# Two blocks of a float32 model joined into one program, with loads, sums, norms and groups in another order

**Trace summary.** The page is one execution under the profiler, slowest core; times in us unless marked ns, Lnnn a source line. Parts: engine busy times, 40 slices in busy tenths (PEclk is TensorE's granted clock), DMA queues, the critical chain, the costliest instruction groups (busy, mean ns, idle before and its releaser), DMA issues. The chain is left out here.

```text
span 2124.1 us, 25898 instructions
## 1 busy us (share of the span) xinstructions
PE 1958.1 (92%) x10102; PEld 1188.8 (56%) x10102; DVE 802.6 (38%) x1957; ACT 447.0 (21%) x1212; POOL 433.2 (20%) x465
## 2 busy tenths in 40 slices
PE   7999897999996999897989993999999989999997
PEld 4566555555553566555445551546579544556973
DVE  1734435211113734436211112145554333455534
ACT  3333211111112333210111110122311112232011
POOL 1101311344331101311333331000330000023100
PEclk9999897999998999897999997999999999999999
DMA  5121066999925121065999953211020021101100
GB/s 212 35 82 40 1 268 241 420 398 365 375 93 215 48 82 41 0 267 193 417 396 381 395 224 114 113 75 70 30 80 1 32 89 68 52 30 70 41 1 40
DMA packets 52824, 323.65 MB, mean 152 GB/s; under 512 B 20876, under 2 KB 22188, under 8 KB 29920
## 3 DMA queue, kind: packets, MB, share of 16 engines
q1 hardware_dynamic: 33344, 292.55, 34.8%
q0 software_dynamic: 19360, 29.45, 3.8%
HBM read 404.47 MB, written 30.93 MB: 205 GB/s over the span
## 5 line engine op out<-in xcount | busy, mean ns | idle before, releaser
L931 PE MATMUL b_bank<-b_arena,b_nat 128*64 128x256 f32 x3008 | 344.3, 382 | 3.6 <-DVE b_nat L1413 2.7
L561 PE MATMUL b_bank<-b_arena 128*128 128x512 f32 (+2 forms) x768 | 308.0, 556 | 2.2 <-issue 2.2
L931 PEld LDWEIGHTS b_bank<-b_arena,b_nat 128*64 128x64 f32 x3008 | 218.9, 138 | 152.6 <-issue 59.7
L1413 DVE TENSOR_TENSOR b_nat<-b_bank,b_prm 128x512 f32<-128x512 f32 x94 | 65.0, 692 | 436.3 <-PE b_bank L913 269.1
L2177 PE MATMUL b_bank<-b_actT,b_ring 128*128 128x512 f32 x512 | 224.0, 594 | 0.0
L561 PEld LDWEIGHTS b_bank<-b_arena 128*128 128x128 f32 x768 | 145.2, 194 | 136.4 <-issue 106.5
L949 PE MATMUL b_bank<-b_arena,b_ebuf 128*64 128x512 f32 x752 | 185.0, 613 | 1.9 <-ACT b_ebuf L1252 1.9
L2163 PE MATMUL b_bank<-b_ring,b_actT 128*128 128x384 f32 (+1 forms) x512 | 174.3, 498 | 5.9 <-DVE b_actT L3025 5.9
L2177 PEld LDWEIGHTS b_bank<-b_actT,b_ring 128*128 128x128 f32 x512 | 96.0, 190 | 114.9 <-issue 113.8
L1385 POOL DMA_INDIRECT y_rows<-b_va,b_rows_ix x94 | 95.5, 1016 | 312.0 <-ACT b_va L1260 302.7
L2163 PEld LDWEIGHTS b_bank<-b_ring,b_actT 128*128 128x128 f32 x512 | 97.6, 194 | 75.2 <-issue 29.7
(11 more groups left out here) (364 smaller groups left out, 2599.6 us busy)
## 6 DMA issues: line engine op xcount, KB each, us to landing
b_arena<-in_w SPq DMA_DIRECT2D x64, 2048.0 KB, 15.0
b_arena<-in_w SPq DMA_DIRECT2D x64, 1024.0 KB, 16.9
b_ring<-in_w_t SPq DMA_DIRECT2D x8, 2048.0 KB, 8.0
b_arena<-in_w SPq DMA_DIRECT2D x8, 1536.0 KB, 10.9
b_ring<-in_w_n2b SPq DMA_DIRECT2D x6, 1536.0 KB, 6.8
b_arena<-in_w_out SPq DMA_DIRECT2D x4, 2048.0 KB, 7.9
b_arena<-y_rows SPq DMA_DIRECT2D x8, 1024.0 KB, 7.9
b_ring<-in_w_out SPq DMA_DIRECT2D x4, 2048.0 KB, 7.8
```

The lines of the kernel that those rows point to most:

```text
L561: ins = pe.matmul(bank[:, 0:width], actT[:, k, tok(i)], w[:, k, :], start=k == 0, stop=k == KD - 1)
L931: ins = pe.matmul(psum[2 + b % 2][f * CAP:(f + 1) * CAP, 0:256], xgT[:, b % 2, k % 4, k // 4, :], w[:, k, f, :], start=k == 0, stop=k == K ...
L1413: return dve.tensor_tensor(out, a, b, op)
```

**Starting point.**

- time, median of 3: 2124.95 us (2124.57 to 2124.98)
- the profiled execution's own time: 2125.96 us
- its span: 2124.1 us
- PE busy: 1958.1 us, 92% of the span
- DVE busy: 802.6 us, 38%
- ACT busy: 447.0 us, 21%
- POOL busy: 433.2 us, 20%

**Task.**

```python
def first_block(x, ...):
    for l in range(DEPTH):
        h = rms_norm(x, attn_norm[l])
        proj = h @ w_in[l]
        ...
        hm = jax.nn.sigmoid(mo) * hm.reshape(B, S, M_WIDTH)
        ha = mla_mixer(cq, ckv, krope, cos, sin, ...)
        hc = chunk_spatial_gating(jax.nn.gelu(cu), jax.nn.gelu(cv), ...)
        y = jnp.concatenate([head_rms_norm(hm, ...), head_rms_norm(ha, ...), head_rms_norm(hc, ...)], axis=-1)
        x = x + y @ w_out[l]
        x = x + hier_moe(rms_norm(x, ffn_norm[l]), w_group[l], b_group[l], w_expert[l], b_expert[l],
                         w1[l], w3[l], w2[l])
    return x
```

**Modification.**

- The two blocks become one program. They share `x`, four of the constants, `ones`, `half`, the eight banks and one set of semaphores; the counts of block two start where those of block one end. The program that cleared semaphores is gone.
- At the start the tiles of `x` are asked for first, each with a semaphore of its own, and the constants are split in two. The sine and cosine tables are made after the first transposes.
- In layer 1 of block one the first two weights (`w_a`, `w_384[0]`), and at the end of block one the first three weights of block two, are asked for once the 42nd product of the experts is out, ahead of the loads of `y_rows`.
- The adds of the experts' results stand at the head of the next layer: tile i is added, then tile i-1 is normed. Block two's first transpose waits for one tile.
- In the second half of attention the recurrent groups (`m_scores`, `m_out`, their norms) come earlier and the `c` groups later.

```diff
-    use += [("wsT", 0)] + attend(9) + scores(1) + [("mout", 0)] + attend(10) + [("c", 0)]
-    use += attend(11) + scores(2) + [("mout", 1)] + attend(12) + [("c", 1)] + attend(13) + scores(3) + [("mout", 2)]
-    use += attend(14) + [("c", 2)] + attend(15) + [("c", 3), ("mout", 3), ("csg", 0)] + attend(16)
-    use += [("csg", 1)] + attend(17)
+    use += [("wsT", 0)] + attend(9) + scores(1) + [("mout", 0)] + attend(10) + scores(2) + [("mout", 1)]
+    use += attend(11) + [("c", 0)] + attend(12) + scores(3) + [("mout", 2)] + attend(13) + [("c", 1), ("mout", 3)]
+    use += attend(14) + [("c", 2), ("csg", 0)] + attend(15) + [("csg", 1), ("c", 3)] + attend(16) + attend(17)
...
# sync, block one
-            sp.dma_start(cn[:, :], A["consts"][:, 0:CN["lvl"]]).then_inc(*did("const", 16))
+            for i in range(T):
+                sp.dma_start(x[:, i, :], A["x"][tok(i), :]).then_inc(sg.sem(f"y_in{i}"), 16)
+                if i == 0:
+                    sp.dma_start(cn[:, :], A["consts"][:, 0:4 * P]).then_inc(*did("const", 16))
+            sp.dma_start(cd[:, :], A["consts"][:, 4 * P:CN["lvl"]]).then_inc(*did("const", 16))
...
-            for i in range(T):
-                sp.dma_start(x[:, i, :], A["x"][tok(i), :]).then_inc(*did("x_in", 16))
...
-                if l:
-                    sp.wait_ge(sg.sem("moe_y"), NB * (l - 1) + 42)
-                load(0, A["w_a"][l], NA)
-                load(1, A["w_384"][l, 0], MW)
-                if l:
-                    sp.wait_ge(sg.sem("moe_y"), NB * l)
+                if l == 0:
+                    load(0, A["w_a"][0], NA)
+                    load(1, A["w_384"][0, 0], MW)
...
+                sp.wait_ge(sg.sem("moe_y"), NB * l + 42)
+                if l < L - 1:
+                    load(0, A["w_a"][l + 1], NA)
+                    load(1, A["w_384"][l + 1, 0], MW)
+                else:
+                    ahead(sp)
                 for r in range(3):
                     sp.wait_ge(sg.sem(f"moe_scattered{r}"), 16 * len(range(r, NB, 3)) * (l + 1))
...
# tensor, block one (ACT, POOL and DVE follow the same order)
-                c_group(0)
-                attend(l, 11)
                 m_scores(l, 2)
                 m_out(l, 1)
+                attend(l, 11)
+                c_group(0)
                 attend(l, 12)
-                c_group(1)
-                attend(l, 13)
                 m_scores(l, 3)
                 m_out(l, 2)
+                attend(l, 13)
+                c_group(1)
+                m_out(l, 3)
                 attend(l, 14)
                 c_group(2)
+                spatial(l, 0)
                 attend(l, 15)
+                spatial(l, 1)
                 c_group(3)
-                m_out(l, 3)
-                spatial(l, 0)
                 attend(l, 16)
-                spatial(l, 1)
                 attend(l, 17)
                 turn_y(l, 0)
...
# vector, block one
+            def added(l, i):
+                if l:
+                    dve.wait_ge(*after(l - 1, f"y_in{i}", 32))
+                    link(stt(x[:, i, :], yb[:, i, 0:D], gates[:, 0, i:i + 1], x[:, i, :], ALU.mult, ALU.add))
+                    stt(x[:, i, :], yb[:, i, D:2 * D], gates[:, 1, i:i + 1], x[:, i, :], ALU.mult,
+                        ALU.add).then_inc(*did("y_added"))
+                else:
+                    dve.wait_ge(sg.sem(f"y_in{i}"), 16)
...
-                for i in range(3):
-                    xn(i)
+                for i in range(3):
+                    added(l, i)
+                    if i:
+                        xn(i - 1)
+                added(l, 3)
+                xn(2)
+                dve.wait_ge(*after(0, "prm", 32))
                 for i in range(3):
                     halves(l, "xT", i, PC["attn"])
                 xn(3)
                 halves(l, "xT", 3, PC["attn"])
+                if l == 0:
+                    angles()
...
-                for i in range(T):
-                    dve.wait_ge(*after(l, f"y_in{i}", 16))
-                    link(stt(x[:, i, :], yb[:, i, 0:D], ...))
-                    stt(x[:, i, :], yb[:, i, D:2 * D], ...).then_inc(*did("y_added"))
+            for i in range(T):
+                added(L, i)
...
# block two
+        def first_weights(sp):
+            sp.dma_start(ring[2][:, 0:KD * NW0], A["w_n2a"][0]).then_inc(*did("w_in2", 16))
+            sp.dma_start(ring[0][:, 0:KD * NW1], A["w_n2b"][0, 0]).then_inc(*did("w_in0", 16))
+            sp.dma_start(ring[1][:, :], A["w_t2"][0, 0]).then_inc(*did("w_in1", 16))
...
-                if l:
-                    pe.wait_ge(*after(l - 1, "ln_done", i + 1))
+                pe.wait_ge(*(after(l - 1, "ln_done", i + 1) if l else x_done(i)))
...
-            pe.wait_ge(sg.sem("const"), 64)
-            pe.wait_ge(*after(0, "ones", 1))
...
# build
-    with nc.sbuf_tensor("x", [P, T, D], F32) as x:
-        with ExitStack() as sems:
-            used = block_one(nc, A, x, sems)
-            with nc.Block() as block:
-                @block.gpsimd
-                def _(pool):
-                    for s in used:
-                        pool.sem_clear(s)
-        block_two(nc, A, x, out)
+    ...
+            with nc.Block() as block:
+                @block.sync
+                def _(sp):
+                    one.sync(sp, first_weights)
+                    two.sync(sp)
+                @block.tensor
+                def _(pe):
+                    one.tensor(pe)
+                    two.tensor(pe)
+                ...
```

More of the change, by code:

```diff
@@ L1 @@
+from collections import namedtuple
 from contextlib import ExitStack
@@ L235 @@
+    "gstate": 3, "ny_gla": 4, "d_arg": 4, "masked": 4, "inv0": 4, "inv": 20, "invT": 24, "state": 3, "y_rec": 4,
+    "ln_mean": 4, "ln_done": 4,
 }
 PER1 = {
[L237 to L244, removed]
+    "const": 24, "w_in0": 48, "w_in1": 48, "w_in2": 32, "w_small": 64, "last": 96, "xn_out": 64, "y_in0": 16,
@@ L245, with __init__ @@
+    "gelu_arg": 4, "gelu": 4, "ms_v": 4, "c_z": 4, "fn": 4, "choices": 4, "ranks": 4, "rows": 1, "late": 1,
+    "over_rows": 1, "r_shift": 1, "y_added": 4, "prm": 0,
 }
+Programs = namedtuple("Programs", "sync tensor scalar gpsimd vector finish")
 class Signals:
-    def __init__(self, nc, ctx, prefix, per):
-        self.nc, self.ctx, self.prefix, self.per = nc, ctx, prefix, per
-        self.sems = {}
+    def __init__(self, nc, ctx, sems, per, base):
+        self.nc, self.ctx, self.sems, self.per, self.base = nc, ctx, sems, per, base
@@ L1332, in _ @@
                 for i in range(T):
-                    pool.wait_ge(*after(l, "ss_x", i + 1))
-                    row_norm(0, i).then_inc(*did("rs_x"))
-                pool.memset(vaug[:, :, :, MD:MD + 1], 1.0).then_inc(*did("vaug"))
+                    pool.wait_ge(*after(l, "ln_sq", i + 1))
+                    row_norm(0, i).then_inc(*did("ln_rs"))
+                pool.memset(vaug[:, :, :, MD:MD + 1], 1.0).then_inc(*did("pad"))
                 pool.wait_ge(*after(l, "ms_c", 1))
@@ L1463, in conv @@
                         link(ins)
-                ins.then_inc(*did("qk_conv"))
-                dve.wait_ge(*after(l, "qk_conv", c + 1))
+                ins.then_inc(*did("conv"))
+                dve.wait_ge(*after(l, "conv", c + 1))
                 dve.engine_nop().then_inc(*free)
             def silu(l, c):
-                dve.wait_ge(*after(l, "qk_tanh", c + 1))
-                stt(qkc[:, c, :], ebuf[:, c % 2, :], 1.0, qkc[:, c, :], ALU.add, ALU.mult).then_inc(*did("qk_silu"))
+                dve.wait_ge(*after(l, "tanh", c + 1))
+                stt(qkc[:, c, :], ebuf[:, c % 2, :], 1.0, qkc[:, c, :], ALU.add, ALU.mult).then_inc(*did("silu"))
             def gates_in(l):
@@ L1532, in queries @@
                 ts(pq[:, i, AH:], pq[:, i, AH:], facs[:, 4, i:i + 1], facs[:, 3, i:i + 1], ALU.mult,
-                   ALU.add).then_inc(*did("pq"))
+                   ALU.add).then_inc(*did("ss_k"))
             def keys(l, i):
-                dve.wait_ge(*after(l, "rqk", i + 1))
+                dve.wait_ge(*after(l, "rs_k", i + 1))
                 ka = qka[:, i % 2, 1]
@@ L1742, in logits @@
                 dve.tensor_copy(lg[:, i, :], bank[:, 0:RW]).then_inc(*free)
-            dve.wait_ge(*after(0, "const", 32))
-            link(dve.tensor_copy(posf[:, :], posi[:, :]))
-            for i in range(T):
-                link(ts(ang[:, 0, i, :], freq, posf[:, i:i + 1]))
-            magic = 12582912.0
-            link(ts(ang[:, 2, :, :], ang[:, 0, :, :], float(1 / (2 * np.pi)), magic, ALU.mult, ALU.add))
-            link(ts(ang[:, 2, :, :], ang[:, 2, :, :], magic, None, ALU.subtract))
@@ L1777, in _ @@
                 conv(l, 0)
+                dve.wait_ge(*after(0, "trig", 1))
                 small_tables(l)
@@ L1889, in _ @@
                 ts(rows_ix[:, :, 0:NE], bank[:, 0:2 * NE].rearrange("p (v c) -> p v c", v=2),
-                   cn[:, CN["half"]:CN["half"] + 1], None, ALU.add).then_inc(*did("rows"))
```

(65 more changed lines are left out.)

431 lines of the change are left out of this document (206 added, 225 removed).

**After the run.** The kernel now needs 1.1% less time.

The kernel after took 2101.93 us (median of 4 runs, 2098.43 to 2102.94) beside 2124.76 us before (4 runs, 2122.60 to 2124.98). The ratio is 0.9892, with a 95% interval of 0.9876 to 0.9908: about 23 us faster. The forecast was 2090 us with a range of 2082 to 2101 us. The direction was right, and the time lies just outside the range, because 12 us of the 35 forecast did not come.

The account below looks back on a forecast made before the run. The prediction took TensorE, busy 92% of the span, to set the time, so only its idle stretches could give time back: 18 + 12 + 2 + 3 = 35 us, hence 2090 us, range 2082 to 2101 us.

Parts of the forecast that it names:

- The join of the blocks: Between block one and block two: TensorE's 33.2 us idle shrinks, projection starts near 1314 behind VectorE's copy, about 18 us gained.
- The weights asked for ahead: At the join of the layers, early weights give nothing; at the join of the blocks they are already there.
- The end of attention: Two layers' 7.7 us waits for GpSimd's last recurrent norm, 15.3 us together: three quarters come back, 12 us.
- The join of the layers: Norms between adds: third tile's norm ends about 659.0, projection starts near 661 instead of 662.8, 1.7 us gained.
- The start: Kernel start: squares by tile start near 5, projection near 17.5 instead of 20.8 behind gains and first weight, 3 us.
- The strongest way to a slower time: Attention: VectorE or ScalarE late, 4 us each step after the tenth, 72 us in all, about 2174 us; slower 0.03.

**Why the prediction was right or wrong.**

**The cause of the gain.** By the medians the kernel got 22.8 us faster. The largest single cause is that 118 semaphore clears between the two blocks are gone, 9 to 11 us; the second is the new order of groups at the end of attention, 8 to 10 us.

At the join of the two blocks lie 16.3 of the 23.0 us between the two profiled executions. There TensorE had waited 33.2 us for the end of block one's program, the clearing of its semaphores, and block two's constants. From the experts' last product to block two's first projection it took 38.0 us before and 20.2 after. GpSimd cleared 118 semaphores one after the other (1313.3 to 1321.1 us in the trace before) while every other engine stood still. Two programs with 120 such clears between them took 35.0 us for this way and 2114.8 us in all, the same two programs without them 25.9 us and 2103.7 us, so the clears are 9.1 us of the way and 11.1 us of the medians. The rest of what two programs without clears gain over the kernel before (38.0 to 25.9 us) is about 3 us. It is found by taking away and was not run alone: constants and small tables are no longer loaded ahead of the transposes, and the weights come first. The last 5.7 us (25.9 to 20.2) are the single program: about 4.4 for transposes that run between the adds, and 1.3 for a weight asked for earlier. By the medians one program is only 1.8 us faster than two without clears.

**The sum took every wait removed as time gained: the step that cost most.** The forecast added 18 us for the join of the blocks, 12 for the two attentions, 2 for the join of the layers and 3 for the start, all of them waits of TensorE, and left the time of the work itself as it was. TensorE's idle time fell by 32.8 us, 2.2 short of the 35. But its busy time rose by 9.8 us, because it was busy at the half clock for 115.0 us instead of 95.3. These are the 12 us that did not come. By place, 1.6 of them are missing in layer 0, 3.4 at the join of the layers, 5.3 in layer 1 and 1.7 at the join of the blocks, and what the start gave over its forecast (0.9) was lost again behind the last join. Part of the 9.8 us belongs to the execution that was profiled: in the five other kernels of this kind without filling TensorE was busy at the half clock for 103 to 114 us. So the time lies 0.9 us outside the range by a real miss in size, and partly by how the clock fell.

**The join of the blocks, forecast 18 us: mechanism right, size nearly right.** The forecast let the projection start behind the last add and VectorE's copy, 18 us sooner. The chain was read rightly, and the start moved by 17.8 us. What was missed is the clock. The projection began at 1307.0 while TensorE was still granted the half clock (0.94 of full on average over its first 64 matmuls), and these took 23.95 us instead of 22.46 before. With TensorE kept busy on matmuls nobody reads they took 22.53 us. So 1.5 us of the 17.8 were given back, and 3 us in two other kernels with the same join (25.4 and 25.5 us). The Trainium skill, page "TensorE: Matmul & The Clock Gate", section "What's actually happening", has the array clock at 1.2 GHz when idle and 2.4 GHz when busy. The traces agree: 0.56 of full in the wait, and 1.00 in the same wait when it was filled.

**The weights asked for ahead: a cost put at nothing.** The forecast gave them no gain at the layer join, which no run here took apart, and took them as already there at the block join, at no cost. With block two's first weights asked for behind the experts' results the way from last product to projection was 21.7 us instead of 20.2, and the time 2101.8 us against 2101.9. The 1.5 us are paid for in advance: the early loads keep the DMA engines 88% busy from 1258 to 1274 us, and one of the experts' gathers then makes TensorE wait 1.3 us. The wait stands in the traces of all four kernels with early weights (1.2 to 1.5 us) and in none of the four without.

**The end of attention, forecast 12 us: a term mis-sized.** The step took three quarters of the two 7.7 us waits as gained, since TensorE had next to no other wait there. The 7.7 us did go, but all waits at the end of attention fell only from 10.8 to 5.5 us in layer 0 and from 10.2 to 5.4 us in layer 1: with the recurrent groups moved forward TensorE waits 1.9 us on ScalarE's exponentials and twice 1.1 us on VectorE, and before the change 3.1 us of other waits stood there, not next to none. Measured by the start of one and the same product in both traces, the new kernel drew 4.3 us further ahead over layer 0's attention and 5.3 us over layer 1's, and the old order put back alone cost 8.4 us (2110.4 against 2101.9 us). So the order is worth 8 to 10 us, not 12.

**The join of the layers, forecast 2 us: a step that failed.** The forecast added and normed tile by tile and put the third tile's norm 12.4 us behind the first add. It came 13.8 us behind it (651.39 + 0.75 - 638.36), because the norm of each tile waits for a power that GpSimd computes, and VectorE stood idle 0.45 us three times: the sum held the adds and norms but not these gaps. The projection started 0.4 us earlier instead of 1.7. It also started at the half clock, so its 64 matmuls took 25.28 us instead of 23.48, and from the last product to the 64th matmul the profiled execution was 1.4 us slower than before. That 1.4 is partly luck: five executions with this order took 47.9 to 49.5 us for it, before it was 48.0, and with the four adds in one run again it was 48.0 and the kernel took 2099.2 us. The order by tile is worth nothing here, and TensorE kept busy at both joins brought 2098.3 us.

**The start, forecast 3 us: right.** It gave 3.9 us. The reason held: what stands behind `x` in the queue (constants, gains, the first weight) set the projection.

**What no step of the forecast had: the clock inside layer 1.** Layer 1 between the 64th matmul of its projection and its last product took 607.6 us, 0.7 less than before, although its attention gained 5.3. One part is the wait of 1.3 us for the gather. The other is where the half clock falls. Four kernels run this part with the same instructions but for the early loads: it took 603.1 us with 51.2 us at the half clock (two programs with clears), 604.8 us with 54.6 (two programs without), 606.5 us with 58.0 (late weights), and 607.6 us with 58.0 and the gather's wait (the kernel after). So 3.4 us more at the half clock cost 1.7 us. Before the change it was 608.3 us with 54.6. What sets how much of it falls where TensorE looks busy was not isolated. The kernel after was profiled in the slowest of its four runs (2102.9 us, the fastest 2098.4), so this stretch may show less gain than other runs had.

The strongest way to a slower time, an order that makes VectorE or ScalarE late at each step of attention, showed only as the waits of 1 to 2 us in attention.

**What to carry to other kernels.**

Look at what stands between two programs: the change of programs costs little by itself (0.3 us here), but semaphores cleared one by one (118 in 7.9 us) hold all engines, and they are busy time of none. When a wait is taken away, add up all waits of the stretch in the new order, not the one removed, and price the next work at the clock that the wait leaves behind: here a projection of 22.5 us took 24.0 to 25.5 us behind an idle stretch. A load moved ahead of a join is not free if something else is loading there: look at the DMA share where it will run. Tile-by-tile order brought nothing where the last tile's chain grew by what each tile now waits for.

**What the runs showed of the hardware.**

- Between the end of one program and the start of the next, with nothing to clear, 0.3 us passed from the last add to SyncE's first load, and TensorE began 0.5 us behind the last add.
- Semaphore clears on GpSimd came one every 0.067 us (118 of them from 1313.3 to 1321.1 us).
- A float32 matmul of 128x128 by 128x512 took 0.86 us at full clock in a row of such matmuls (22 of them in 19.0 us).
- With the DMA engines 88% busy on weights, a gather of the experts' rows came late enough to make TensorE wait 1.3 us; with them 3% busy it did not wait.
- Block one, the same but for its early loads, put its last product at 1281.1, 1282.5, 1285.8 and 1286.8 us in four profiled executions, and the clock was at half for different times and at different places in them. Differences of 3 us between medians say little here without the trace. The Trainium skill, page "TensorE: Matmul & The Clock Gate", section "What's actually happening", says of the slow matmuls at a kernel's start that their number differs between runs of one kernel. These traces agree in kind: at the join of the layers the half clock lasted 4.0 us into the projection in one execution and 1.0 us in another.
